# A decoder step with paged attention and an expert layer: the sample's query first, and the last value tiles along block 0's chain

### What does this kernel compute?

```python
rq, rk, rv, rg, dq, dk, dv = token_mix_inputs(h, g_mix, w_in, pos)     # RMSNorm(h) @ W_in, split, rotary on rq and rk
ro, ret_state = retention(rq, rk, rv)                                  # 4 heads; prompt in chunks of 128, sample from state_ret
do = diff_attn(dq, dk, dv, lam, rel_bias)                              # two softmax maps, their difference weighs the values
# sample: k_past = cache_diff_k[page_table], v_past = cache_diff_v[page_table]   (8 x 2048 positions x 512)
h = h + concat(head_norm(ro) * silu(rg), head_norm(do) * (1 - lam_init)) @ w_out
h = h + softmax(rms_norm(h, g_cross) @ w_mq @ mk.T / 16) @ mv @ w_mo   # 4 heads, 256 memory tokens
q = rms_norm(h, g_ffn) @ w_pq                                          # router: 8 heads, two halves, 128 sub-keys each
idx, g = top16(top16(q1 . sub_keys1) + top16(q2 . sub_keys2)), softmax # 128 experts a token
h = h + sum_k g_k * gelu(h_n . peer_u[idx_k]) * peer_v[idx_k]
y = rms_norm(h, g_final)
```

### What was edited?

The first projection takes the sample's block first, and VectorE copies its query before the memory rows are normed. Eighteen key tiles instead of twelve stand ahead of the attention steps, fourteen in them, none behind. The last twelve value tiles (rows 5 to 7 of the sample) get homes of their own and stand at set places: two after each of block 0's output jobs, one in and two after its query jobs, two and one in its memory attention, one after each of the first memory output jobs. The states are loaded before them. The sample's two halves are normed separately, the second in group 1. Blocks 1 to 3 and the sample are turned aside through the common turn buffers at other places, and only block 0's rows of x are loaded again before its residual, the rest ahead of the third router weight tile.

```diff
-KEYS_AHEAD = 12
+KEYS_AHEAD = 18
...
+X_ORDER = (SMP, 0, 1, 2, 3)
 JOBS = [(t, u) for t, (_, _, k) in enumerate(WTILES) if k[0:2] != "pq"
-        for u in (range(NMEM) if k == "mem" else GROUPS[int(k[-1])] if k[-1] in "012" else range(NB))]
+        for u in (range(NMEM) if k == "mem" else GROUPS[int(k[-1])] if k[-1] in "012" else X_ORDER if k == "dq" else range(NB))]
...
+LATE = 5
+LATE_FIRST = 5
...
 
     out, uses, last = [], [0] * 4, [None] * 4
     for n, (kind, b, g) in enumerate(TILES):
-        slot = (b * GRP + g) % 4 if kind == "v" else (b * GRP + g) % RING
+        if kind == "v" and b >= LATE:
+            slot = (GRP * (b - LATE) + g) % RING
+        else:
+            slot = (b * GRP + g) % 4 if kind == "v" else (b * GRP + g) % RING
...
-        all_values = DB * GRP
-        new_states = all_values + DB
+        ring_values = LATE * GRP
+        all_values = DB * GRP + DB
+        new_states = ring_values + LATE_FIRST + DB
+        LATE_HOME = [at("r2", 2560, 2048), at("r1", 1024, 2048), at("r1", 3072, 2048)]
+
+        def tile_home(n):
+            kind, b, _ = TILES[n]
+            return (LATE_HOME if kind == "v" and b >= LATE else SLOT)[TILE_SLOT[n][0]]
...
-                    sp.dma_start(HR[:, 0:NBLK, :], x_prompt.rearrange("b (u p) d -> p (b u) d", p=P)).then_inc(s["x_again"], 16)
-                    sp.dma_start(HR[0:DB, SMP, :], x_sample.rearrange("b t d -> (b t) d")).then_inc(s["x_again"], 16)
+                    sp.dma_start(HR[:, 0, :], x_prompt[0, 0:P]).then_inc(s["x_again"], 16)
...
-                    sp.wait_ge(s["tile_used_pe"], all_values)
+                    sp.wait_ge(s["tile_used_pe"], ring_values)
                     sp.dma_start(MKR, mk_p.rearrange("l b (u p) h d -> p (l b u) (h d)", p=P)).then_inc(s["mkr_loaded"], 16)
                     sp.dma_start(MV, mv_p.rearrange("l b (u p) h d -> p (l b u) (h d)", p=P)).then_inc(s["mv_loaded"], 16)
...
+                if kind == "pq0" and c0 == 1024:
+                    sp.wait_ge(s["tile_used_pe"], all_values)
+                    sp.dma_start(HR[:, 1:NBLK, :], x_prompt.rearrange("b (u p) d -> p (b u) d", p=P)[:, 1:NBLK, :]).then_inc(s["x_again"], 16)
+                    sp.dma_start(HR[0:DB, SMP, :], x_sample.rearrange("b t d -> (b t) d")).then_inc(s["x_again"], 16)
...
-                if n == DB * GRP + 6 * GRP:
+                if n == DB * GRP + LATE * GRP:
                     pool.wait_ge(s["job_ready"], first_job("rv") + NB)
                     pool.wait_ge(s["line_ps"], H)
                     pool.wait_ge(s["past_ps"], 1)
                     pool.wait_ge(s["z_ready"], 1)
                     for i in range(DB):
                         pool.dma_start(NEW_STATE[i], state_ret[0, i].rearrange("h d e -> d h e")).then_inc(s["states_loaded"], 16)
-                pool.indirect_dma_start(SLOT[slot], None, k_rows if kind == "k" else v_rows,
+                    pool.wait_ge(s["ret_out"], NBLK)
+                    pool.wait_ge(s["rqm_ready"], 1)
+                pool.indirect_dma_start(tile_home(n), None, k_rows if kind == "k" else v_rows,
                                         bass.IndirectOffsetOnAxis(kv_idx[:, b * GRP + g:b * GRP + g + 1].bitcast(U32), 0)
...
+            dve.wait_ge(s["job_taken_act"], taken_by(first_job("dq"))[1])
+            dve.tensor_copy(SRQ[0:DB, :], RK[0:DB, SMP, :]).then_inc(s["sq_saved"], 1)
+            invert(1)
+            for u in range(NMEM):
+                dve.wait_ge(s["turned"], NB + u - 1)
+                normed(1, u, P, X0[:, u, :], GM, XN[(NB + u) % 2]).then_inc(s["xn_ready"], 1)
...
-            dve.wait_ge(s["job_taken_act"], taken_by(first_job("dq") + SMP)[1])
-            dve.tensor_copy(SRQ[0:DB, :], RK[0:DB, SMP, :]).then_inc(s["sq_saved"], 1)
             for k in keys[0:KEYS_AHEAD]:
...
                                              in1=WM[q % 2][:, 0:n], op0=ALU.mult, op1=ALU.add).then_inc(s["w_ready"], 1)
-                if st < NBLK * H:
+                if KEYS_AHEAD + st < DB * GRP:
...
-            late_keys = keys[KEYS_AHEAD + NBLK * H:]
...
-            key_tile(*late_keys[0])
             for b in range(NB):
                 rows_t(NB + b, DQT)
             turned_row("rk", 0, RKEY, 2)
-            key_tile(*late_keys[1])
             turned_row("rk", 1, RKEY, 2)
-            for k in late_keys[2:]:
-                key_tile(*k)
...
-            for b in range(DB):
+            for b in range(LATE):
                 value_sums(b)
...
                 if b == 3:
                     head_norm(0, 0, 1, SQ)
-                if b == 4:
-                    head_norm(1, 1, NBLK, SQ)
-                if b == 6:
-                    state_rows_laid()
-            dve.wait_ge(s["dif_row_ready"], DB)
-            dve.tensor_copy(DIF[0:DB, SMP, :], PS[0:DB, 7, :]).then_inc(s["dif_row_ready"], 1)
+            head_norm(1, 1, NBLK, SQ)
...
+                dve.wait_ge(s["x_again"], 16 if g == 0 else 48)
                 residual("mix", g)
...
-                    dve.wait_ge(s["tile_used_pe"], all_values)
+                    value_sums(LATE)
+                    state_rows_laid()
+                    dve.wait_ge(s["tile_used_pe"], ring_values)
                     for e in range(4):
...
                         dve.tensor_scalar(cneg[:, z], cneg[:, z], MSCALE, None, ALU.mult).then_inc(s["cmax_ready"], 1)
+                        if g == 0:
+                            value_sums(LATE + 1)
...
                 if g == 0:
+                    value_sums(LATE + 2)
                     dve.wait_ge(s["ns_stored"], 16 * DB)
...
+                    dve.wait_ge(s["dif_row_ready"], DB)
+                    dve.tensor_copy(DIF[0:DB, SMP, :], PS[0:DB, 7, :]).then_inc(s["dif_row_ready"], 1)
...
-            def values(b):
-                if b == 0:
+            def value_tile(b, g):
+                if (b, g) == (0, 0):
                     pe.wait_ge(s["coef_ready"], 1)
                     pe.matmul(PS[0:DB, 7, :], zeros[:, 0:DB], const("decayT"), start=True, stop=False, skip_group_check=True)
-                else:
+                elif g == 0:
                     weigh(b - 1)
+                n = tile_no("v", b, g)
+                tile_arrived(pe, n)
+                c0 = 128 * b + 32 * g
+                for j in range(TPR):
+                    last = pe.matmul(PS[32 * j:32 * j + 32, 6, :], S[:, c0:c0 + 32],
+                                     tile_home(n)[:, 512 * j:512 * j + 512], start=(g == 0), stop=(g == GRP - 1 and j > 0))
+                last.then_inc(s["tile_used_pe"], 1)
+                if g == GRP - 1:
+                    pe.matmul(PS[0:HC, 6, :], sself_e[0:DB, b, :], DVS[0:DB, :], start=False, stop=True).then_inc(s["pv_done"], 1)
+
+            def values(b):
                 for g in range(GRP):
-                    n = tile_no("v", b, g)
-                    tile_arrived(pe, n)
-                    c0 = 128 * b + 32 * g
-                    for j in range(TPR):
-                        last = pe.matmul(PS[32 * j:32 * j + 32, 6, :], S[:, c0:c0 + 32],
-                                         SLOT[TILE_SLOT[n][0]][:, 512 * j:512 * j + 512], start=(g == 0), stop=(g == GRP - 1 and j > 0))
-                    last.then_inc(s["tile_used_pe"], 1)
-                pe.matmul(PS[0:HC, 6, :], sself_e[0:DB, b, :], DVS[0:DB, :], start=False, stop=True).then_inc(s["pv_done"], 1)
+                    value_tile(b, g)
+
+            late_done = [0]
+
+            def late_values(count):
+                for i in range(late_done[0], late_done[0] + count):
+                    value_tile(LATE + i // GRP, i % GRP)
+                late_done[0] += count
...
 
-            def block0(i):
-
-                if i == 0:
-                    pe.wait_ge(s["mix_ready"], 1)
-                    turn(N_MIX, mixed_pieces(0), ROWS[0])
-                else:
-                    xt_ready(N_MIX + 1)
-                    job(first_job("mix0") + i - 1)
+            def mixed_turn(b):
+                pe.wait_ge(s["mix_ready"], b + 1)
+                turn(N_MIX[b], mixed_pieces(b), ROWS[b])
 
             jobs("rv", between_rv)
-            for i in range(DB - NB):
-                block0(i)
-                values(NB + i)
-            weigh(DB - 1)
+            mixed_turn(0)
+            xt_ready(N_MIX[0] + 1)
+            jobs("mix0", lambda i: late_values(2))
 
...
+                late_values(LATE_PLACES.get((g, *place), 0))
+
+            LATE_PLACES = {(0, "cross", 0): 2, (0, "cross", 1): 1, (0, "mo", 0): 1, (0, "mo", 1): 1}
...
                 if g == 0 and i == 0:
-                    mixed_aside(1)
+                    mixed_turn(1)
                     pe.wait_ge(s["mkr_loaded"], 16)
                     for e in range(4):
+                        if e == 2:
+                            late_values(1)
+                            xt_ready(N_MIX[1] + 1)
                         for k in range(2):
...
                 if g == 0 and i == 1:
                     new_states_made()
```

(115 more changed lines are left out.)

### What does the profiler show before the change?

How to read it: one execution, slowest core, us unless ns; L and a number is a source line. 1 busy time by engine, 2 the same in 40 slices (tenths; PEclk the granted TensorE clock), 3 DMA queues, 4 the chain that set the end, 5 groups by cost and what they waited for, 6 DMA issues and landing times.

```text
span 2203.4 us, 17776 instructions
## 1 busy us (share of the span) xinstructions
PE 1469.5 (67%) x6236; PEld 652.7 (30%) x6236; DVE 1342.0 (61%) x2861; ACT 205.9 (9%) x464; POOL 1070.0 (49%) x1126
## 2 busy tenths in 40 slices
PE   6989989878644308999533489994005994004998
PEld 3444444324532204433321133651001221001222
DVE  2778983513698974620589841686999925995001
ACT  3113300001100001001110001100000001000000
POOL 0411111300126654545554445557777777776773
PEclk9999999879877558999855699997557997556999
DMA  7787445974669998998989889999999999999997
GB/s 268 261 297 267 154 159 193 352 289 131 240 236 406 408 405 337 404 377 332 400 343 368 341 341 364 357 340 410 409 410 409 409 409 409 410 411 409 409 409 299
DMA packets 219113, 748.24 MB, mean 340 GB/s; under 512 B 20384, under 2 KB 25248, under 8 KB 208656
## 3 DMA queue, kind: packets, MB, share of 16 engines
q0 software_dynamic: 160368, 616.91, 71.8%
q1 hardware_dynamic: 50464, 121.24, 14.9%
q10 hardware_dynamic: 8192, 8.95, 1.1%
HBM read 736.98 MB, written 10.04 MB: 339 GB/s over the span
## 4 chain that ended last, share of the span: by engine, by line
PE 42%; DMA 25%; DVE 15%; POOL 9%; issue 6%; ACT 2%; another core or an unknown queue 0%; ACTq 0%; DVEq 0%; SPq 0%; POOLq 0%
PE ps L1891 17%; DMA arena<-in_peer_u,arena 16%; PE ps L1669 12%; POOL arena L633 9%; DMA arena<-in_peer_v,arena 8%; DVE arena L1317 7%; DVE arena L987 4%; PE ps L2067 4%; PE ps L1665 1%; DMA arena<-in_cache_diff_v,arena 1%; PE ps L1774 1%; PE ps L1673 1%; PE ps L2080 1%; PE ps L1626 1%; PE ps L2090 1%
## 5 line engine op out<-in xcount | busy, mean ns | idle before, releaser
L633 POOL DMA_INDIRECT arena<-in_peer_u,arena x520 | 487.6, 938 | 451.1 <-DVE arena L1317 218.8
L1317 DVE CUSTOM_DVE_ANT_0 arena<-arena,ps 128x1024 f32<-128x1024 f32 x512 | 611.4, 1219 | 64.4 <-DMA arena<-in_peer_u,arena 49.1
L633 POOL DMA_INDIRECT arena<-in_peer_v,arena x520 | 493.9, 950 | 286.5 <-PE ps L1891 154.9
L1891 PE MATMUL ps<-arena 128*32 128x512 f32 x2048 | 558.8, 602 | 13.1 <-DMA arena<-in_peer_v,arena 6.9
L1669 PE MATMUL ps<-arena 128*128 128x512 f32 x896 | 415.5, 619 | 10.6 <-ACT arena L685 7.1
L1891 PEld LDWEIGHTS ps<-arena 128*32 128x32 f32 x2048 | 151.0, 110 | 388.2 <-issue 284.5
L1669 PEld LDWEIGHTS ps<-arena 128*128 128x128 f32 x896 | 173.7, 198 | 233.7 <-issue 224.5
L987 DVE TENSOR_TENSOR arena<-arena 128x256 f32<-128x256 f32 (+11 forms) x299 | 188.8, 668 | 25.9 <-DMA arena<-bias_lines 9.2
L1882 PE MATMUL ps<-arena 128*128 128x128 f32 x4 | 1.5, 374 | 291.2 <-DVE arena L987 291.2
L987 DVE TENSOR_TENSOR arena<-arena,ps 128x512 f32<-128x512 f32 (+6 forms) x59 | 48.8, 830 | 205.6 <-PE ps L1669 71.2
L627 POOL DMA_INDIRECT arena<-in_cache_diff_k,arena x32 | 44.6, 1392 | 191.4 <-DVE arena L1045 153.6
(11 more groups left out here) (230 smaller groups left out, 1227.0 us busy)
## 6 DMA issues: line engine op xcount, KB each, us to landing
arena<-in_w_pq SPq DMA_DIRECT2D x12, 2048.0 KB, 18.7
arena<-in_w_in SPq DMA_DIRECT2D x7, 2048.0 KB, 11.1
arena<-in_w_out SPq DMA_DIRECT2D x6, 2048.0 KB, 14.8
arena<-in_w_mq SPq DMA_DIRECT2D x6, 2048.0 KB, 15.2
arena<-in_w_mo SPq DMA_DIRECT2D x6, 2048.0 KB, 19.7
arena<-in_peer_u,arena POOLq DMA_INDIRECT x520, 11.2
arena<-in_peer_v,arena POOLq DMA_INDIRECT x520, 14.3
arena<-in_cache_mem_k SPq DMA_DIRECT2D x8, 1024.0 KB, 6.9
```

The lines of the kernel that those rows point to most:

```text
L633: return pool.indirect_dma_start(slot, None, table[0], bass.IndirectOffsetOnAxis(idx.bitcast(U32), 0))
L1317: dve.tensor_tensor_reduce(row, row, x_copy(b), 1.0, 0.0, ALU.mult, ALU.add, DOTS[:, k:k + 1]).then_inc(s["u_used"], 1)
L1891: last = pe.matmul(PS[32 * j:32 * j + 32, 6 + half, :], window(n, i, j), row[:, 512 * half:512 * half + 512], start=(n == 0 and i == 0), s ...
```

### What were the times without the change?

| what | us |
|---|---|
| median of three runs | 2205.24 (2202.23 to 2205.36) |
| profiled execution | 2205.22, span 2203.4 |
| TensorE busy | 1469.5 (67%) |
| VectorE busy | 1342.0 (61%) |
| GpSimd busy | 1070.0 (49%) |
| gathers of peer_u and peer_v, 520 each, GpSimd busy | 487.6 and 493.9 |
| value tile gathers (32), GpSimd busy | 31.9 |
| key tile gathers (32), GpSimd busy | 44.6 |

### What was expected?

It took projection jobs, then the VectorE/TensorE chain, then block 0's residual and DMA-filling expert gathers as bounds. 20 + 25 - 6 gave 39 us, hence 2166 us; range 2143 to 2186 us.

### Did it help?

Faster: a run takes 1.4% less time than it did.

The changed kernel takes 2171.51 us in the median of four runs (2167.25 to 2174.77), the kernel before 2203.73 us on the same chip: the ratio is 0.9855 with a 95% interval of 0.9834 to 0.9877, or 32 us less.

A forecast was written before the change was run, and what follows sets the result against it.

The forecast's parts named there:

- 20 + 25 - 6: The forecast's sum in us: 20 from earlier key tiles, 25 from the value tiles, less 6 for tiles back in block 0's chain.
- second and third term: The 25 us won at block 0's residual by moving value tiles, and the 6 us taken off for eight returning tiles.
- The value tiles: Between 405 us and block 0's residual: with only two late tiles between the jobs, residual at about 447 us, 25 us won.
- Eight tiles back in block 0's chain: Inside block 0's chain: eight value tiles return at about 1 us of TensorE each, half hidden; 6 us taken off.
- The early key tiles: Start and attention steps: sample's job some 20 us earlier, six key tiles leave the last steps and the stretch behind; 20 us.
- The four tiles behind the attention steps: Behind the attention steps: the chain of waits holds the first late key tile and the last two, about 14 us.
- The two attention steps without a tile: The last two attention steps: without a key tile they give perhaps 8 us more.
- An earlier first gather: Expert stage from 646 us: gathers fill the DMA engines, so an earlier first gather moves the end nearly one for one.
- The other side: Block 0's way to its router: late tiles, rest of x and weights collide; about 2215 us, chance of slower 0.04.

### Why was the prediction right, and where its terms were off?

The forecast of 2166 us, 39 us faster, held with 2171.51 us, 32 us faster. The main cause of the gain is the place of the sample's last twelve value tiles. Before, TensorE worked through four of them ahead of block 0's first output job, four between its two output jobs and four behind, with waits for transfers, and VectorE summed all twelve before it took up block 0's residual (the output jobs' result added to x). After, two stand between the jobs and ten behind. From the first rv job (the projection of the retention's values) to the residual the kernel took 139.1 us before (334.57 to 473.71) and 109.6 us after (325.43 to 434.98). Of these 29.6 us, 16.1 lie ahead of the first output job, 5.8 between the two and 7.7 behind. The seven projection jobs of the stretch became only 2.5 us shorter (50.6 to 48.1 us), so a higher granted clock of TensorE explains little of it. With the tiles put back at their old places and everything else as changed, that stretch took 143.3 us and the kernel 2211.54 us, 40 us more than changed.

The total came out closer than its terms. At the first expert gather the change won 9.1 us ahead of the first rv job, 29.6 us in the stretch behind it, and gave 2.1 us back: 36.6 us, where the forecast had 20 + 25 - 6. That the second and third term came out better than forecast, and made up for most of what the first lacked, is luck.

- **The value tiles, 25 us expected.** Right, and a little small: the stretch lost 29.6 us. With the value tiles moved and the key tiles as before the kernel took 0.9898 of the time before (0.9876 to 0.992), 22 us less. The prediction took the 20.77 us in the chain for a wait. They are a tile's transfer, and half of it passed beside the first output job (433.88 to 443.99 us): TensorE's own waits between the two output jobs were 4.6 us. What left the path is TensorE's work on ten tiles together with such waits; the four tiles ahead of the first output job alone held TensorE from 418.61 to 433.88 us, 5.7 us of it waiting. The new loads alone bring nothing: with them and the tiles at the old places TensorE waited 34.1 us for value tiles between 330 and 500 us, 13.0 before and 7.1 after. The new places with the old loads were not run.

- **Eight tiles back in block 0's chain, 6 us expected.** About right. They stand behind the first query job, and from there to the first expert gather the kernel took 105.6 us before (483.71 to 589.35) and 110.7 after (442.00 to 552.71), 5 us more. Ahead of it 3 us were won: the query job follows the residual by 7.0 us, before by 10.0.

- **The early key tiles, 20 us expected.** This is the step that failed: with the sample's query first and eighteen key tiles ahead, but the value tiles where they were, the kernel took 0.9976 of the time before (0.9957 to 0.9995), 5 us less. It had three parts. The four tiles behind the attention steps were sized well: from the end of the steps to the first rv job it was 55.3 us before and 41.9 after, 13.4 us less for 14 expected, and 41.9 us in every run without these tiles. The two attention steps without a tile were to give 8 us and gave nothing: the last four steps took 43.1 us with a tile in each and with a tile in the first two. Without the tile the chain goes through TensorE's projection jobs (7.1 us each) and takes as long. And a cost was put at nothing: six more tiles of 2.29 + 2.29 us need 27.5 us, and the early start gave VectorE 19.9; its waits for key tiles also grew from 3.3 to 6.4 us. Eighteen tiles ended at 134.5 us, twelve before at 124.4, and TensorE's next work waits for what VectorE does behind them. Its first projection job of the steps began at 139.08 us, 9 us later than before (130.07). In the three profiles with eighteen tiles the first attention step came at 145.6 to 147.0 us, in the three others at 139.8 to 142.2. With sixteen tiles ahead and one in each step that projection job began at 130.07 us again, and the kernel took 2162.16 us, 0.9827 of the time before (0.981 to 0.9845; the changed kernel 0.9855).

- **An earlier first gather moves the end nearly one for one.** Held: the first expert gather came 36.6 us earlier and the profiled span ended 38.0 us earlier. From that gather to the end it was 1607.6 to 1614.1 us in all six profiles. The DMA share of the expert stage stayed at 1.03.

- **The other side, that late loads collide with the weights.** It did not decide the outcome, but there is a trace of it. The load of the first query weights took 12.2 us before, 24.2 us in the changed kernel and 25.7 us with the value tiles moved and the key tiles as before. In this last kernel the first query job waited 9.98 us and started as the weights landed, and from the residual to the first expert gather 10 us were given back; in the changed kernel the job started 0.5 us after ScalarE's copy, the other thing that it waits for. Which of the other loads lengthened this one was not tried.

### What carries over to other kernels?

When work that is not needed yet stands between two links of the chain that starts the longest stage, first move it behind them, even if its data then comes later; the wait that matters is that of the chain, not of the tile. A wait seen on one engine is worth its length only if no other engine fills the same step: take the step's length, with and without, from steps of the same kind. And before work is brought forward, add up whether it fits into the idle time there (here 27.5 us into 19.9): what is left over holds back all that the engine does next, and whoever waits for that.

### What did the runs show of the hardware?

Two gathers of 1 MB more beside it brought the bias table (four loads of 256 KB) about 5 us later (first used at 145.61 us, and at 140.77 without them), though the stretch's DMA share was still under 1 (0.92). The Trainium skill, page "DMA: Bandwidth & Descriptors", section "Queues, rings and completion order", states that each DMA engine goes round-robin among the queues that have work, packet by packet. The trace agrees as far as it goes: the table's load on ScalarE's queue slowed with the gathers on GpSimd's, and did not go ahead of them; no row here shows the single packets.

The DMA share of a stretch does not tell how long one load in it takes: the first 2 MB of the query weights took 24.2 us in the changed kernel and 12.2 us before, both in stretches with a share of 1.03.

Single executions of one program differ by 8 us in four runs of the changed kernel (2167.25 to 2174.77) and by 18 us in thirteen of the kernel before (2194.63 to 2212.27), and the first rv job came 3.7 us apart in two profiles with the same order of work up to it. A milestone is better compared by the length of one stretch: that from the end of the attention steps to the first rv job repeated within 0.1 us in four profiles (41.9 us).
